# A gated linear recurrence in tiles of 128 rows: the masked pairs of a tile as one block-diagonal product per head

## The chip, the core and the metric

The kernel runs on one core of one Trainium2 chip. Its metric is the device time in microseconds, taken as the median of the runs shown. All times of instructions below come from one profiled execution. TensorE is called PE, VectorE DVE, ScalarE ACT, GpSimd POOL and SyncE SP.

## The reference

One decoder layer over 1024 tokens and 16 meta tokens, width 1024: a joint input projection, sparse attention, an HGRN2 recurrence, a gated merge with an output projection, a top-4-of-32 mixture of experts, and a final norm. The change touches the recurrence alone:

```python
def hgrn2_chunk(state, inp):
    q, kk, v, logf = inp
    b = jnp.cumsum(logf, axis=2)
    mask = jnp.tril(jnp.ones((C, C), dtype=bool))
    ...
    scores = jnp.einsum('bhtd,bhtsd,bhsd->bhts', q, decay, kk)
    o = jnp.einsum('bhts,bhse->bhte', scores, v) + jnp.einsum('bhtd,bhde->bhte', q * jnp.exp(b), state)
    new_state = (jnp.exp(b_last[:, :, 0, :])[..., None] * state
                 + jnp.einsum('bhsd,bhse->bhde', kk * jnp.exp(b_last - b), v))
    return new_state, o
```

There are 4 heads of 128 by 128. An output row is the sum of what the state gives and of what the earlier rows of its own chunk give through masked scores.

## The kernel before

The program runs stages one after the other, with a barrier between them: projection, attention, recurrence with merge and router logits (`stage_recur`), routing, experts, combination. `stage_recur` takes the sequence in 9 tiles of 128 rows, and each tile in 4 blocks of 32 rows (`BL`, `NB4`). A block is a chunk of the recurrence: the pairs (row t, earlier row s) are formed inside a block of 32 alone, and what lies before the block comes through the state.

The stage is a software pipeline of 12 turns t. In turn t the recurrence's inputs of tile t are prepared (`forget`, `running_sum`, `scale`), the recurrence of tile t-1 is computed, tile t-3 is merged (two branch products, mix, output product) and tile t-4 is normed and routed. Each engine's order is written out by hand in the loop over t at the end of its block and is strictly in order. A turn begins here with the transposes of `turn(i)` on PE. Turns 1 and 2 have a recurrence but no merge (they split weights on ACT and DVE instead), turn 3 has a merge but no norm, turns 4 to 9 have all, turns 10 and 11 have no recurrence.

For one tile of the recurrence PE does this in order:

- `pairs(i)`: per block j and head h a product of 32 rows by 32 into the bank `ps_o` (L1542). Block j lands on partitions 32j to 32j+31, columns 32h to 32h+31.
- `outer(i, j)`: 4 products with 32 contracted rows, giving k^T v of block j in `ps_s[:, j % 2]` (L1562). It waits until the state update of block j-2 has read that bank.
- `outputs(i, j)`: for each head a product of the scaled queries of block j with the state (128 contracted rows, 32 output rows, 128 columns, L1575), and directly after it the product of the masked pairs of the block with the values, added to the same place of `ps_o` (32 contracted rows, 32 output rows, L1577). It waits for the state that block j-1 left (`s_s`).

The order on PE within turns 4 to 9 is: `turn`, `turn_attention`, `pairs`, `turn_recurrence`, `turn_keys`, first branch product (24 matmuls of 512 columns, L1609), `outer` 0 and 1, `outputs` 0, `outer` 2, `outputs` 1, second branch product (L1609), `turn_xn` twice and `route` (L1582, L1645), `outer` 3, `outputs` 2 and 3, `turn_mix` twice (L1582), output product (48 matmuls, L1629). Every fp32 product is issued as two passes, each with a weight load of its own, so that the trace has two records for each `pe.matmul` of fp32; a transpose has one.

DVE turns `ps_o` into the tile `at` in `mask(i)`: a clamp (L1235) and a multiplication with the triangular mask `cmask` (L1237), both on 128 partitions with 4 times 32 columns. It then does the second half of the branch transposes (`branch_lo`, L1302), the running sum (L1243), `gate_attention`, the state updates of blocks 0 and 1 (`states`, L1262), the norm, `gate_recurrence` (L1312, L1315), the state updates of blocks 2 and 3, `bias`, `mix_lo`, `normalize` and `scale`. ACT's `statistics` reads `ps_o` (L1466) once `outputs(i, 3)` is done. POOL zeroes the first state at the start of the stage; `s_st0` tells that this is done. SP loads the next tile's `v` after `outputs(i, 3)`.

Of the kernel before, what the change touches and what calls it, by code (L numbers as in the profile page):

```python
# [11 lines left out]
ALU = mybir.AluOpType  # L12
# [3 lines left out]
P = 128  # L16
# [22 lines left out]
HG_HEADS, HG_D = 4, 128  # L39
# [914 lines left out]
BL = 32  # L954
NB4 = P // BL
# [3 lines left out]
def stage_recur(nc, io, scr, ident, lg):  # L959
    used = []  # L960
    with ExitStack() as ctx:
        def sb(name, shape, dt=F32):
            return ctx.enter_context(nc.sbuf_tensor(name, shape, dt))

        def banks(name, n):
            return ctx.enter_context(nc.psum_tensor(name, [P, n, 512], F32))

        def sem(name):
            used.append(ctx.enter_context(nc.semaphore(name)))
            return used[-1]  # L970
# [10 lines left out]
        cmask = sb("g_cmask", [P, HG_HEADS, BL])  # L981
        qf = sb("g_qf", [P, 2 * HGW])
        v = sb("g_v", [P, HGW])
# [13 lines left out]
        qs = sb("g_qs", [P, HGW])  # L997
        ks = sb("g_ks", [P, HGW])
        kst = sb("g_kst", [P, HGW])
        at = sb("g_at", [P, HG_HEADS, BL])  # L1000
        state = sb("g_state", [P, NB4, HGW])
        sq4 = sb("g_sq", [P, HG_HEADS, P], F16)
        st4 = sb("g_st4", [P, 4, HG_HEADS])
# [20 lines left out]
        ps_q, ps_fk, ps_o, ps_t = (banks(n, 1)[:, 0, :] for n in ("g_ps_q", "g_ps_fk", "g_ps_o", "m_ps_t"))  # L1024
# [15 lines left out]
        s_st0 = sem("g_state_zeroed")  # L1040
# [14 lines left out]
        s_at = sem("g_masked_ready")  # L1055
# [42 lines left out]
        def blocks(ap):  # L1098
            return ap.rearrange("p (c t) -> p c t", t=BL)

        def tile_in(t):
            return t if 0 <= t < NT else None

        def recurred(t):
            return t - 1 if 0 <= t - 1 < NT else None

        def merged(t):
            return t - 3 if 0 <= t - 3 < OT else None

        def normed(t):  # L1110
            return t - 4 if 0 <= t - 4 < OT else None

        def rows_of(m):
            return slice(m * P, (m + 1) * P)

        def rows_in(m):
            return slice((m + 1) * P, (m + 2) * P)
# [48 lines left out]
        @block.gpsimd  # L1166
        def _(pool):
            pool.memset(ones[:, :], 1.0).then_inc(s_cst, 1)
            pool.memset(cmask[:, :, :], 0.0).then_inc(s_cst, 1)
            pool.memset(state[:, 0, :], 0.0).then_inc(s_st0, 1)  # L1170
            pool.wait_ge(s_cst, 2)
            pool.memset(blocks(ones[:, :])[:, :, 0:1], 0.0).then_inc(s_cst, 1)
            for j in range(NB4):
                pool.wait_ge(s_cst, 3 + j)

                pool.affine_select(out=cmask[BL * j:BL * (j + 1), :, :], in_=cmask[BL * j:BL * (j + 1), :, :],
                                   compare_op=ALU.is_gt, fill=1.0, base=0, pattern=[[0, HG_HEADS], [-1, BL]],
                                   channel_multiplier=1).then_inc(s_cst, 1)
            for t in range(2, TURNS):
                m, x, n = merged(t), normed(t), merged(t + 1)  # L1180
                if n is not None:
                    if n:
                        pool.wait_ge(s_bt, 2 * n - 1)
                    pool.dma_start(br[:, :], scr["att"][rows_in(n), :]).then_inc(s_br, 16)
                    if n:
                        pool.wait_ge(s_mix, n)
                    else:
                        pool.wait_ge(s_wlo, WROWS)
                    pool.dma_start(gate, scr["proj"][rows_in(n), C_GA:IN_COLS].rearrange("p (g c) -> p g c", g=2)
                                   ).then_inc(s_gate, 16)  # L1190
                if x is not None:
                    pool.wait_ge(s_xs, x + 1)
                    pool.dma_start(scr["xn"][rows_of(x), :], xs[:, :, :].rearrange("p c d -> p (c d)")).then_inc(s_xns, 16)
                if m is not None:
                    pool.wait_ge(s_h2, m + 1)
                if n is not None:
                    pool.dma_start(hin, scr["h"][rows_in(n), :]).then_inc(s_hin, 16)
                if m is not None:
                    pool.dma_start(scr["h2"][rows_of(m), :], h2).then_inc(s_h2s, 16)
            pool.wait_ge(s_h2s, 16 * OT)  # L1200
            pool.wait_ge(s_xns, 16 * OT)

        @block.vector
        def _(dve):
            ch = Chain(dve, s_dv)
# [26 lines left out]

            def mask(i):
                dve.wait_ge(s_a, i + 1)
                ch.link(dve.tensor_scalar(at[:, :, :], ps_o[:, 0:HG_HEADS * BL].rearrange("p (h t) -> p h t", t=BL),  # L1235
                                          -BIG, BIG, ALU.max, ALU.min))
                dve.tensor_tensor(at[:, :, :], at[:, :, :], cmask[:, :, :], ALU.mult).then_inc(s_at, 1)  # L1237

            def running_sum(i):
                dve.wait_ge(s_lf, i + 1)  # L1240
# [10 lines left out]
            def states(i, js):  # L1251
                dve.wait_ge(s_dec, i + 1)
                for j in js:

                    dve.wait_ge(s_ps, i * NB4 + (j + 1))
                    if j == 0:
                        dve.wait_ge(s_st0, 1)
                    if j == NB4 - 1:
                        dve.wait_ge(s_o, i * NB4 + 1)
                    for h in range(HG_HEADS):  # L1260
                        c = slice(h * P, (h + 1) * P)
                        last = dve.scalar_tensor_tensor(out=state[:, (j + 1) % NB4, c], in0=state[:, j, c],  # L1262
                                                        scalar=dec[:, h, j:j + 1], in1=ps_s[:, j % 2, c],
                                                        op0=ALU.mult, op1=ALU.add)
                    last.then_inc(s_s, 1)
                    dve.wait_ge(s_s, i * NB4 + (j + 1))
# [88 lines left out]
            for t in range(TURNS):  # L1355
                i, r, m, x = tile_in(t), recurred(t), merged(t), normed(t)
# [9 lines left out]
                if r is not None:  # L1366
                    mask(r)
# [6 lines left out]
                if r is not None:  # L1374
                    states(r, (0, 1))
# [4 lines left out]
                if r is not None:  # L1380
                    states(r, (2, 3))
# [134 lines left out]
        def _(pe):  # L1516
# [48 lines left out]
            def outputs(i, j):  # L1565
                if j == 0:
                    pe.wait_ge(s_at, i + 1)
                if 4 * i + j:
                    pe.wait_ge(s_s, 4 * i + j)
                else:  # L1570
                    pe.wait_ge(s_st0, 1)
                r = slice(BL * j, BL * (j + 1))
                for h in range(HG_HEADS):
                    c = slice(h * P, (h + 1) * P)
                    pe.matmul(ps_o[r, c], qs[:, h * P + j * BL:h * P + (j + 1) * BL], state[:, j, c],  # L1575
                              start=True, stop=False)
                    last = pe.matmul(ps_o[r, c], at[r, h, :], v[r, c], start=False, stop=True)  # L1577
                last.then_inc(s_o, 1)

            def turn_rows(src, c):  # L1580
# [67 lines left out]
            for t in range(TURNS):  # L1648
                i, r, m, x = tile_in(t), recurred(t), merged(t), normed(t)
# [12 lines left out]
                if r is not None:  # L1662
                    outer(r, 0)
                    outer(r, 1)
                    outputs(r, 0)
                    outer(r, 2)
                    outputs(r, 1)
# [6 lines left out]
                if r is not None:  # L1674
                    outer(r, 3)
                    outputs(r, 2)
                    outputs(r, 3)
# [976 lines left out]
```

## Time and profile before

| | |
|---|---|
| median of 3 runs | 2879.27 us (2878.48 to 2883.59) |
| the profiled execution, its own time | 2874.82 us |
| span of its trace | 2873.3 us |
| busy shares of the span | PE 85%, DVE 70%, ACT 52%, POOL 10% |
| `stage_recur`'s turns 1 to 9 | 931 to 1427 us of the span |

The busy shares are means over stages with different limits. The stage of the recurrence takes about a fifth of the span; the experts, which follow, take nearly half of it. In the trace, "128*32 128x32" behind a PE instruction gives the stationary operand's rows and columns and then the moving operand. The granted clock of PE is a share of 2.4 GHz.

### The profile page before, as it was taken

What the parts mean: (1) busy time and instruction counts of PE and PEld (TensorE: products, weight loads), DVE (VectorE), ACT (ScalarE), POOL (GpSimd) and SP (SyncE); (2) the same over time, 40 slices, a digit from 0 to 9 for tenths busy, and PEclk for the clock granted to TensorE, in tenths of its full rate; (3) what the DMA queues carried; (4) which work ended last, traced back from release to release, by engine and by line L of the source; (5) the groups of instructions that cost most, each with busy time, mean ns of one, the idle gap of its engine ahead of it and who ended that gap; (6) DMA issues with size and microseconds to landing.
All of it is one profiled execution on the core that took longest, in us unless ns stands there. A gap on an engine that the chain in (4) does not pass through costs nothing. (4 is left out here: it accounts for less than half of the span.)

```text
span 2873.3 us, 64272 instructions
## 1 busy us (share of the span) xinstructions
PE 2441.0 (85%) x26137; PEld 1916.3 (67%) x26137; DVE 2014.5 (70%) x2751; ACT 1480.3 (52%) x2077; POOL 296.8 (10%) x368
## 2 busy tenths in 40 slices
PE   6839998988995589999945999999999999999940
PEld 5725555544553344444425999999999999999940
DVE  4136899987852544434345888888888999999936
ACT  4033333332223323222204778778888899999831
POOL 0011000000000000000005111011100001000013
PEclk9959999999997578777866999999999999999975
DMA  5242543410002312121108999999999999999937
GB/s 187 79 146 69 159 132 98 117 45 37 30 30 103 116 43 79 56 77 48 55 23 269 333 331 320 325 343 337 349 352 357 367 399 398 399 401 405 391 143 278
DMA packets 169017, 590.79 MB, mean 206 GB/s; under 512 B 20304, under 2 KB 26072, under 8 KB 167832
## 3 DMA queue, kind: packets, MB, share of 16 engines
q1 hardware_dynamic: 135096, 472.96, 45.5%
q0 software_dynamic: 33760, 115.60, 11.9%
q8 instruction: 111, 1.82, 0.3%
q14 instruction: 50, 0.41, 0.0%
HBM read 508.28 MB, written 80.23 MB: 205 GB/s over the span
## 5 line engine op out<-in xcount | busy, mean ns | idle before, releaser
L2070 DVE SCALAR_TENSOR_TENSOR e_w<-e_raw,e_w 128x2048 f16<-128x2048 f32 x384 | 876.2, 2289 | 120.3 <-ACT e_w L2066 116.0
L2066 ACT ACTIVATE e_w<-e_raw 128x2048 f16<-128x2048 f32 x384 | 738.8, 1937 | 149.3 <-PE e_acc L2230 98.8
L2230 PE MATMUL e_acc<-e_xT,e_w 128*128 128x128 f16 (+2 forms) x12288 | 764.4, 224 | 5.6 <-ACT e_yT L2426 2.0
L2230 PEld LDWEIGHTS e_acc<-e_xT,e_w 128*128 128x128 f16 x12288 | 754.4, 98 | 7.8 <-DVE e_w L2070 2.3
L2230 PE MATMUL e_acc<-e_a,e_w 128*128 128x128 f16 (+2 forms) x6144 | 385.6, 225 | 3.7 <-DVE e_a L2326 3.7
L2230 PEld LDWEIGHTS e_acc<-e_a,e_w 128*128 128x128 f16 x6144 | 376.8, 98 | 3.8 <-DVE e_w L2070 3.8
L906 PE MATMUL a_ps_x<-a_fw,xnT 128*128 128x512 f16 x840 | 200.8, 381 | 0.0
L906 PE MATMUL a_ps_l<-a_fw,xnT 128*128 128x512 f16 x792 | 191.0, 384 | 9.6 <-ACT a_fst L786 9.6
L659 DVE MAX8 a_top<-a_score 128x8 f32<-128x272 f32 (+6 forms) x224 | 188.6, 842 | 5.8
L660 DVE MATCH_REPLACE8 a_score<-a_top,a_score 128x272 f32<-128x272 f32 (+6 forms) x224 | 184.9, 825 | 0.0
L906 PEld LDWEIGHTS a_ps_l<-a_fw,xnT 128*128 128x128 f16 x792 | 78.5, 102 | 94.4 <-issue 20.8
L906 PEld LDWEIGHTS a_ps_x<-a_fw,xnT 128*128 128x128 f16 x840 | 83.7, 102 | 82.5 <-issue 4.5
L778 ACT COPY a_pT<-a_ps_t 128x512 f32<-128x512 f32 (+3 forms) x112 | 55.3, 494 | 151.7 <-PE a_ps_t L879 151.7
L682 DVE CUSTOM_DVE_ANT_0 a_lg<-a_ps_l,a_drop 128x144 f32<-128x144 f32 (+7 forms) x64 | 49.5, 773 | 119.6 <-PE a_ps_l L869 106.6
L762 ACT ACTIVATE a_rel<-a_ps_x 128x144 f32<-128x144 f32 (+7 forms) x64 | 42.5, 664 | 148.2 <-PE a_ps_x L857 148.2
L2118 POOL DMA_INDIRECT e_xg<-scratch_xn,e_idx x44 | 86.4, 1963 | 172.2 <-DMA e_idx<-scratch_token 167.9
L1609 PE MATMUL m_ps_m<-m_w,m_brT 128*128 128x512 f16 x384 | 101.4, 428 | 1.5 <-DVE m_big L1308 1.5
L334 PE MATMUL p_acc<-p_wp,xnT 128*128 128x266 f16 x864 | 100.9, 278 | 0.0
L891 PEld LDWEIGHTS a_ps_o<-a_val,a_pT 128*128 128x128 f32 x704 | 89.8, 196 | 15.5 <-ACT a_pT L778 8.6
L568 POOL DMA_DIRECT2D scratch_proj<-a_fst x68 | 37.4, 550 | 584.3 <-ACT a_fst L786 572.9
L857 PE MATMUL a_ps_x<-a_ikT,a_iqT 128*128 128x512 f32 (+4 forms) x224 | 88.7, 517 | 8.8 <-ACT a_rel L762 6.8
L1629 PE MATMUL m_ps_m<-m_w,m_mixT 128*128 128x512 f16 x384 | 95.8, 415 | 0.0
(296 smaller groups left out, 2953.2 us busy)
## 6 DMA issues: line engine op xcount, KB each, us to landing
e_raw<-in_w_gate SPq DMA_DIRECT2D x128, 1024.0 KB, 8.3
e_raw<-in_w_up SPq DMA_DIRECT2D x128, 1024.0 KB, 7.1
e_raw<-in_w_down SPq DMA_DIRECT2D x128, 1024.0 KB, 8.1
scratch_y<-a_start SPq DMA_DIRECT2D x8, 2400.0 KB, 21.5
scratch_proj<-a_fst POOLq DMA_DIRECT2D x68, 256.0 KB, 2.3
a_fraw<-in_w_in POOLq DMA_DIRECT2D x16, 1024.0 KB, 5.9
m_big<-scratch_proj POOLq DMA_DIRECT2D x8, 1024.0 KB, 6.1
scratch_y<-e_yr POOLq DMA_DIRECT2D x16, 512.0 KB, 7.8
```

The source lines that it names most:

```text
L334: last = pe.matmul(acc[:, b, 0:CW], xnT[:, xp, k, t * P:(t + 1) * P], wp[:, u % 2, wq, k, :], start=(k == 0 and p == 0), stop=(k == KT - 1 ...
L659: ch.link(dve.max(top8[:, :], s))
L660: ch.link(dve.match_replace(s, top8[:, :], s, TAKEN))
L857: last = pe.matmul(ps_x[:, c // 512, 0:e - c], iqT[:, i % 2, h, :], ikT[:, FRONT + c:FRONT + e], start=True, stop=True)
L891: last = pe.matmul(ps_o[:, h * HD:(h + 1) * HD], pT[:, n % 2, t, :], val[:, t, v:v + HD], start=(t == 0), stop=(t == i))
L906: last = pe.matmul(fill_bank(u), xnT[:, xp, k, t * P:(t + 1) * P], fw[:, c % 2, wq, k, :], start=(k == 0 and p == 0), stop=(k == KT - 1 an ...
L1609: last = pe.matmul(ps_m[:, n, :], brT[:, j, xp, k, :], wsp[:, wq, KH * j + k, n * 512:(n + 1) * 512], start=(k == 0 and p == 0), stop=(k = ...
L1629: last = pe.matmul(ps_m[:, n, :], mixT[:, xp, k, :], wsp[:, wq, 2 * KH + k, n * 512:(n + 1) * 512], start=(k == 0 and p == 0), stop=(k == ...
L2066: act.activation(w[:, n % RING, 0, :, :], raw[:, n % RAW, :, :], ACT.Copy, scale=WS).then_inc(s_hi, 1)
L2070: dve.scalar_tensor_tensor(out=w[:, n % RING, 1, :, :].rearrange("p k f -> p (k f)"), in0=raw[:, n % RAW, :, :].rearrange("p k f -> p (k f ...
L2118: pool.indirect_dma_start(out=xg[0:h, a_, :], out_offset=None, in_=scr["xn"], in_offset=bass.IndirectOffsetOnAxis(ap=idx[0:h, a_:a_ + 1], ...
L2230: last = pe.matmul(bank[:, o:o + cap], w[:, n % RING, wp, k, f * P:(f + 1) * P], x[:, s * KPB + k, xp, 0:cap], start=first, stop=done)
```

## The change

The tile `at` becomes 128 by 128 per head, with the masked pairs of block j at rows and columns 32j to 32j+31 and zeros elsewhere, zeroed once by POOL. The product with the values is then taken once per head over all 128 rows, ahead of the four state products of block 0, with `start` on the first head's product alone. The state products add to what it left. The mask's multiplication is split in four, one for each block of 32 partitions, and the clamp goes to a tile `low` of its own. The waits on `s_st0` ask for 2 instead of 1.

```diff
-        at = sb("g_at", [P, HG_HEADS, BL])
+        low = sb("g_low", [P, HG_HEADS, BL])
+        at = sb("g_at", [P, HG_HEADS, P])
...
             pool.memset(state[:, 0, :], 0.0).then_inc(s_st0, 1)
+            pool.memset(at[:, :, :], 0.0).then_inc(s_st0, 1)
...
             def mask(i):
                 dve.wait_ge(s_a, i + 1)
-                ch.link(dve.tensor_scalar(at[:, :, :], ps_o[:, 0:HG_HEADS * BL].rearrange("p (h t) -> p h t", t=BL),
+                dve.wait_ge(s_st0, 2)
+                ch.link(dve.tensor_scalar(low[:, :, :], ps_o[:, 0:HG_HEADS * BL].rearrange("p (h t) -> p h t", t=BL),
                                           -BIG, BIG, ALU.max, ALU.min))
-                dve.tensor_tensor(at[:, :, :], at[:, :, :], cmask[:, :, :], ALU.mult).then_inc(s_at, 1)
+                for j in range(NB4):
+                    r = slice(BL * j, BL * (j + 1))
+                    last = dve.tensor_tensor(at[r, :, r], low[r, :, :], cmask[r, :, :], ALU.mult)
+                last.then_inc(s_at, 1)
...
             def outputs(i, j):
                 if j == 0:
                     pe.wait_ge(s_at, i + 1)
+                    for h in range(HG_HEADS):
+                        c = slice(h * P, (h + 1) * P)
+                        pe.matmul(ps_o[:, c], at[:, h, :], v[:, c], start=(h == 0), stop=False)
                 if 4 * i + j:
                     pe.wait_ge(s_s, 4 * i + j)
                 else:
-                    pe.wait_ge(s_st0, 1)
+                    pe.wait_ge(s_st0, 2)
                 r = slice(BL * j, BL * (j + 1))
                 for h in range(HG_HEADS):
                     c = slice(h * P, (h + 1) * P)
-                    pe.matmul(ps_o[r, c], qs[:, h * P + j * BL:h * P + (j + 1) * BL], state[:, j, c],
-                              start=True, stop=False)
-                    last = pe.matmul(ps_o[r, c], at[r, h, :], v[r, c], start=False, stop=True)
+                    last = pe.matmul(ps_o[r, c], qs[:, h * P + j * BL:h * P + (j + 1) * BL], state[:, j, c],
+                                     start=False, stop=(h == HG_HEADS - 1))
                 last.then_inc(s_o, 1)
```

## Rows read from the trace of the kernel before

**Rows 1.** The page: span, PE's busy row, PE's granted clock in 40 slices.

```profile
span 2873.3 us, 64272 instructions
...
PE 2441.0 (85%) x26137; PEld 1916.3 (67%) x26137; DVE 2014.5 (70%) x2751; ACT 1480.3 (52%) x2077; POOL 296.8 (10%) x368
...
PEclk9959999999997578777866999999999999999975
```

**Rows 2.** Busy time by stretch, for turns 3 and 5 from `turn` to `turn`.

```profile
core 0: us, PE busy (x) PEld busy (x) DVE busy (x) ACT busy (x) POOL busy (x), PEclk, DMA share, GB/s
...
1025.11:1073.90 48.79, 45.94 (x253) 24.00 (x254) 20.78 (x43) 12.50 (x26) 1.07 (x2) 0.84 0.16 49
...
1131.42:1189.16 57.74, 52.73 (x278) 26.88 (x277) 25.05 (x48) 15.02 (x32) 2.75 (x5) 0.79 0.21 69
```

**Rows 3.** Groups by line over 925 to 1415 us: records, busy us, mean ns.

```profile
L1577 PE MATMUL g_ps_o<-g_v,g_at 32*32 32x128 f32 x288 | 82.0, 380 | 0.0
L1575 PE MATMUL g_ps_o<-g_state,g_qs 128*32 128x128 f32 x288 | 81.3, 379 | 0.0
```

**Rows 4.** PE's work on `ps_o` behind the pairs, turns 1, 3, 5 and 8.

```profile
core 0: us, PE busy (x), PEclk, DMA share, GB/s
937.00:975.00 38.00, 18.23 (x64) 0.50 0.19 58
...
1036.00:1061.00 25.00, 12.61 (x64) 0.86 0.09 28
...
1137.00:1174.00 37.00, 15.45 (x64) 0.78 0.21 71
...
1318.00:1356.00 38.00, 16.57 (x64) 0.72 0.15 46
```

**Rows 5.** PE in order of time, pass by pass, `outputs` 0 and `outputs` 1 of turn 5.

```profile
1145.54 0.27 PE L1575 MATMUL g_ps_o<-g_state,g_qs 128*32 128x128 f32 x1
1145.74 0.29 PE L1577 MATMUL g_ps_o<-g_v,g_at 32*32 32x128 f32 x1
...
1145.87 0.27 PE L1577 MATMUL g_ps_o<-g_v,g_at 32*32 32x128 f32 x1
...
1150.83 0.42 PE L1577 MATMUL g_ps_o<-g_v,g_at 32*32 32x128 f32 x1
1151.18 0.42 PE L1575 MATMUL g_ps_o<-g_state,g_qs 128*32 128x128 f32 x1
...
1151.39 0.42 PE L1575 MATMUL g_ps_o<-g_state,g_qs 128*32 128x128 f32 x1
```

**Rows 6.** PE in order of time: runs of one shape, turns 4 and 5.

```profile
1079.37 5.34 PE L1609 MATMUL m_ps_m<-m_w,m_brT 128*128 128x512 f16 x24
...
1132.82 0.90 PE L1542 MATMUL g_ps_o<-g_qe,g_ke 128*32 128x32 f32 x32
...
1148.07 1.15 PE L1562 MATMUL g_ps_s<-g_v,g_kst 32*128 32x128 f32 x8
...
1153.43 6.77 PE L1609 MATMUL m_ps_m<-m_w,m_brT 128*128 128x512 f16 x24
...
1162.65 1.97 PE L1645 MATMUL m_ps_t<-m_wr,m_xT 128*128 128x32 f32 x16 [0.68 <-ACT m_xT L1461]
```

**Rows 7.** Four stretches of turn 5, columns as in rows 2.

```profile
1143.80:1148.00 4.20, 4.20 (x33) 2.56 (x32) 3.99 (x10) 0.95 (x2) 0.00 (x0) 1.00 0.00 2
1150.00:1153.00 3.00, 3.00 (x12) 1.03 (x12) 0.73 (x1) 0.00 (x0) 0.00 (x0) 0.50 0.02 5
...
1156.50:1160.00 3.50, 3.50 (x18) 1.62 (x16) 0.00 (x0) 0.00 (x0) 0.00 (x0) 1.00 0.00 0
...
1166.70:1173.90 7.20, 7.20 (x27) 2.26 (x26) 0.41 (x2) 0.00 (x0) 0.00 (x0) 0.50 0.37 140
```

**Rows 8.** DVE and ACT in order of time, turns 1 and 5, with idle time before.

```profile
972.59 0.28 ACT L1466 ACTIVATE g_sq<-g_ps_o 128x128 f16<-128x128 f32 x1 [20.94 <-PE g_ps_o L1577]
...
1137.35 0.29 DVE L1237 TENSOR_TENSOR g_at<-g_at,g_cmask 128x128 f32<-128x128 f32 x1
...
1139.38 0.69 DVE L1302 TENSOR_TENSOR m_brT<-m_ps_t,m_brT 128x512 f16<-128x512 f32 x1 [1.74 <-ACT m_brT L1419]
...
1162.64 1.11 DVE L1262 SCALAR_TENSOR_TENSOR g_state<-g_state,g_dec,g_ps_s 128x128 f32<-128x128 f32 x4
```

More of the change, by code:

```diff
@@ L1256, in states @@
                     if j == 0:
-                        dve.wait_ge(s_st0, 1)
+                        dve.wait_ge(s_st0, 2)
                     if j == NB4 - 1:
```

## The prediction, made before the changed kernel was run

> **What bounds the kernel now.** I read the page first. PE is busy for 85% of the span, and its granted clock is below 9 tenths from slice 14 to slice 20, where the recurrence runs [rows 1]. The busy share alone says nothing about this stage, so I next read a turn by itself. From one `turn` to the next, turn 5 takes 57.74 us, PE is busy for 52.73 us of them and DVE for 25.05 us [rows 2]. PE's order there is written by hand and in sequence, and its few idle gaps are short hand-offs to ACT and DVE. So PE sets the length of turns 3 to 9. Turns 1 and 2 look different, but their long stretch of `outputs` is on the path too: ACT sat idle for 20.94 us until the last product of L1577, and only then could it begin the statistics [rows 8], on which `normalize`, `scale` and the next `turn` follow.
>
> The third view is what PE spends on `outputs`. The two lines have 288 records each and together 163 us of busy time [rows 3], but matmul records overlap, so I take the merged time: 18.23 us in turn 1 and in turn 2, 12.61 us in turn 3, and between 15.45 and 16.57 us in each of the six turns 4 to 9, about 16.0 [rows 4]. That is 145 us for 9 tiles with 64 passes each.
>
> The fourth view goes pass by pass, and the reader is to look at the starts. At full clock the second pass of a product starts 0.13 us after the first (1145.74 to 1145.87), but the first pass of the next product, which has another shape, starts 0.20 us after the last one (1145.54 to 1145.74). At half clock the same two distances are 0.21 us (1151.18 to 1151.39) and 0.35 us (1150.83 to 1151.18) [rows 5]. The shape changes with every product: 128 by 32, 32 by 32, and back. Where the shape stays, runs go without that gap: 8 passes of L1562 take 1.15 us including the last one's tail, 32 small passes of L1542 take 0.90 us [rows 6]. So 0.07 us (full) or 0.14 us (half) of each product is what the change of shape costs, and a tile has 32 such changes.
>
> The fifth view is the clock. In 1143.8 to 1148 PE has the full 2.4 GHz. In 1150 to 1153, with no idle time at all but after alternating products, it has 1.2 GHz, after the dense branch product it has 2.4 GHz again, and through `outputs` 2 and 3 it has 1.2 GHz once more [rows 7]. The branch product behind `outputs` 1 pays for the first fall: 6.77 us for 24 matmuls that take 5.34 us at the full clock [rows 6].
>
> **The change, part by part.** Removed: 16 small products per tile, 32 passes. Added: 4 products of 128 by 128, 8 passes. The trace has no such product in this stage. Its nearest rows are L1562, which loads 128 columns and moves 128 at 0.135 us a pass (1.15 us less a tail of some 0.15, over 7.5), and L1645, with a full 128 by 128 weight tile, at 0.12 us a pass [rows 6]. The bounds are 0.12 and 0.20 us at full clock. I take 0.13, the value of its neighbours. The 16 state products stay, but now four follow each other in one shape, so their passes go at 0.13 or 0.21 us instead of alternating with 0.20 or 0.35. Bounds: as L1542 shows, nothing stands outside such a run, and at worst every pass keeps the gap.
>
> A tile then has 40 passes and few changes of shape: into and out of the full products, and out of each run of state products. `outputs` 0 is 16 passes and two changes: 2.3 us at full clock, 3.7 us at half. `outputs` 1 is 8 passes and one change: 1.1 or 1.9 us. `outputs` 2 and 3 are 16 passes and one change: 2.2 or 3.5 us. A tile costs 5.6 us at full and 9.1 us at half clock, where 64 passes in 32 pairs cost 32 x 0.333 = 10.7 us and 32 x 0.563 = 18.0 us.
>
> Turns 1 and 2: all `outputs` run at half clock and are set apart by `outer` products with 32 rows, so I leave the clock at half: 18.0 - 9.1 = 9.0 us saved each, 18 us together. Everything behind waits for the statistics and comes forward with them.
>
> Turn 3: 12.6 us become 5.6 us, and the second branch product, now behind dense products, runs at full clock and saves about 1.2 us. But here no norm stands between that branch product and `outer` 3. The state of block 2 needs DVE's L1312 and L1315 first; in turn 5 these and the update end 3.55 us after the branch product (1160.20 to 1163.75) [rows 6, 8]. PE will be there after `outer` 3 and `outputs` 2, 2.2 us, and wait 1.4 us. Net 6.8 us.
>
> Turns 4 to 9: `outputs` 0 and 1 at full clock, 3.4 us. Between the second branch product and `outputs` 2 stand the two norm transposes with their gaps and the router's small products, which the change does not touch, and after them the clock fell before. I therefore take `outputs` 2 and 3 near half clock, 3.3 us. That gives 6.7 us against 16.0, 9.3 us saved, and the branch product saves 1.4 us (6.77 to 5.34). What follows (`turn_mix`, output product) I leave as it was. The state of block 2 is hidden here by the norm's transposes and the router, which take PE over 4 us. `bias`, for which `turn_mix` waits, ends some 0.7 us before PE gets there. Saved: 10.7 us a turn, 64 us for six.
>
> DVE's mask: one multiplication of 0.29 us becomes four on 32 partitions with 128 elements each. The trace shows none; from below each costs nothing beyond a quarter of the old one, from above 0.29 us, so the mask is 0 to 0.9 us longer. I take 0.8. In turns 4 to 9 DVE sat idle for 1.74 us behind the mask, until ACT's part [rows 8], which hides it, and the product that needs `at` comes 8 us later. In turns 1 and 2 it moves the running sum and the first state by half a microsecond, behind which PE now has 3.7 us of `outputs` 0 before it needs them. Without that cover it would be 9 x 0.8 = 7 us. The second zeroing by POOL is one memset more at the head of the stage, before turn 0's first products; half a microsecond at most, and hidden by the loads. No DMA is added or moved; those that hang on `outputs` (the next `v`, the weights behind it on SP) come forward with it.
>
> Sum: 18 + 6.8 + 64.2 = 89 us. The profiled execution took 2874.8 us and would take 2786; the median of the runs shown is 4.5 us above it, so I forecast 2879.3 - 89 = **2790 us**. Its own range, 2778 to 2802, takes the neighbours' clock 12 us better or worse.
>
> **A rule against this change.** Records show passes of one shape 0.13 us apart although each has its own weight load, so that load lies beside the pass before [rows 5]. The Trainium skill ("TensorE: Matmul & The Clock Gate", section on packing small matmuls) says that a weight load overlaps matmuls in flight only when it goes to another row group. State products and full products take all row groups, so by that rule each load would stand outside; the trace disagrees, since the two passes within a state product do overlap. It is kept as a rival below.
>
> **The rivals.**
>
> - The gap is paid by every pass with all rows, not by the change of shape. Then 40 passes cost 0.20 or 0.35 us: 8.0 or 14.0 us a tile. Turns 1 and 2 save 4 each, turn 3 saves 3, the others, half at each level, 5 each: 41 us, **2838 us**. Against it: the passes at 0.13 us within a product and L1542's 0.028 us [rows 5, 6]. This is the case that the skill's rule would give.
> - The clock does not follow. The `outputs` of turns 4 to 9 lie 72% at half clock now ((16.0 - 10.7) / 7.3). With the same shares they cost 7.9 us, save 8.1 us, and the branch product saves nothing: 49 + 18 + 5 = 72 us, **2807 us**. For it: the changed kernel adds no work. Against it: the clock fell in alternating products and rose in dense ones, both without idle time [rows 7]. The skill's same page (section on why this matters for kernels) lets the clock fall at idle gaps; by that rule alone it would be this case, since no gap is removed.
> - The clock also holds through `outputs` 2 and 3. Then those cost 2.2 us, and `turn_mix` and the output product some 2 to 3 us less: 4 us more in six turns, **2766 us**. Against it: the norm's gaps are as they were.
> - Slower: all state products now add onto what a product over the whole bank wrote, and each pass waits until the one before has been written. It costs its whole record, 0.42 us [rows 5]: 360 x 0.42 = 151 us against 145, and with the mask uncovered 7 us more: **2892 us**. It decides from 0.40 us a pass (145 / 360). Against it: the two passes of a product add to one place 0.13 us apart.
> - Nothing gained, because another engine holds the turn: **2879 us**. DVE is busy for 25 of 57.7 us [rows 2], so it would have to be a chain of waits that I overlook.
>
> **How the numbers follow.** Chances: the forecast 0.65, the clock not following 0.13, the clock better 0.08, the gap on every pass 0.08, nothing gained 0.04, slower 0.02. A range of 2764 to 2812 us holds the first three and leaves out 0.14 with the last three. 0.2% of the median is 5.8 us, about what can be told from no change; faster by more 0.94, within 0.04, slower 0.02.
>
> **What would show it.** Passes of L1575 in one run 0.13 us apart at full clock, `outputs` near 6.7 us in turns 4 to 9 and 9.1 in turns 1 and 2, full clock from `outer` 0 to the end of the second branch product, a wait of PE for the state in turn 3, none at `mask`. It is wrong if the state products keep 0.20 us, if 1.2 GHz is granted in `outputs` 1, or if PE waits for `bias` or a state update in turns 4 to 9.

## The result, and the profile after

The changed kernel takes 2758.35 us (median of 4 runs, 2746.8 to 2761.01) against 2878.88 us, a ratio of 0.957 with a 95% interval of 0.9552 to 0.9587: 120.5 us less. The forecast was 2790 us in a range of 2764 to 2812, so the gain was 31 us larger than forecast and the time lies 6 us below the range.

The page of the changed kernel, the three lines that answer to [rows 1]:

```profile
span 2754.5 us, 63868 instructions
...
PE 2321.4 (84%) x25921; PEld 1897.9 (69%) x25921; DVE 2022.2 (73%) x2778; ACT 1480.5 (54%) x2077; POOL 298.6 (11%) x369
...
PEclk9959999999999579899759999999999999999975
```

PE lost 216 instructions, 24 passes in each of 9 tiles, and 120 us of busy time. The span fell by 118.8 us, all of it in turns 0 to 9, whose length from `turn` to `turn` went from 513 to 394 us. DVE was busy for 8 us more, which lengthened nothing. The clock's digits show where to look: before, ten slices in a row stood at 5 to 8 tenths in the middle; now five do, and they stand among nines.

Turns 2 to 6 of the changed kernel, from `turn` to `turn`, with columns as in [rows 2]:

```profile
965.52:999.67 34.15, 15.48 (x116) 13.15 (x117) 21.94 (x45) 14.54 (x27) 1.07 (x2) 0.65 0.43 147
...
999.67:1040.14 40.47, 35.73 (x229) 22.02 (x230) 21.61 (x46) 12.51 (x26) 1.07 (x2) 0.96 0.19 59
1040.14:1083.30 43.16, 38.15 (x253) 23.99 (x252) 25.82 (x51) 15.02 (x32) 2.74 (x5) 0.96 0.28 92
...
1083.30:1128.23 44.93, 39.92 (x254) 24.80 (x253) 25.92 (x51) 15.02 (x32) 2.74 (x5) 0.92 0.27 88
1128.23:1175.61 47.38, 42.37 (x253) 26.26 (x252) 25.91 (x51) 15.02 (x32) 2.74 (x5) 0.86 0.26 84
```

Turn 3 went from 48.79 to 40.47 us and turn 5 from 57.74 to 44.93 us [rows 2]. The column after POOL's is the granted clock: 0.79 before in turn 5, 0.92 now. Turns with the same work take 43.16, 44.93 or 47.38 us, and the shorter ones are those with the higher clock.

PE in order of time in turn 4 of the changed kernel. L1568 is `outer`, L1576 the new product, L1584 the state products, L1617 and L1637 the branch and the output product:

```profile
1052.52 1.16 PE L1576 MATMUL g_ps_o<-g_v,g_at 128*128 128x128 f32 x8
1053.61 1.06 PE L1584 MATMUL g_ps_o<-g_state,g_qs 128*32 128x128 f32 x8
1054.60 1.15 PE L1568 MATMUL g_ps_s<-g_v,g_kst 32*128 32x128 f32 x8
1055.68 1.06 PE L1584 MATMUL g_ps_o<-g_state,g_qs 128*32 128x128 f32 x8
1056.68 5.35 PE L1617 MATMUL m_ps_m<-m_w,m_brT 128*128 128x512 f16 x24
...
1067.46 2.53 PE L1584 MATMUL g_ps_o<-g_state,g_qs 128*32 128x128 f32 x16
...
1072.94 10.52 PE L1637 MATMUL m_ps_m<-m_w,m_mixT 128*128 128x512 f16 x48
```

Read the starts. Eight state passes take 0.99 us to the next line (1053.61 to 1054.60), which includes one change of shape. The sixteen of `outputs` 2 and 3 hold a surprise, which turn 6 shows best, since they run at 1.2 GHz there throughout. The first line below is that stretch, the other two are two moments of PE in it:

```profile
1157.60:1160.40 2.80, 2.80 (x18) 2.03 (x17) 1.31 (x5) 0.00 (x0) 0.00 (x0) 0.50 0.91 341
...
1158.07 0.63 PE L1584 MATMUL g_ps_o<-g_state,g_qs 128*32 128x128 f32 x2
...
1158.92 0.64 PE L1584 MATMUL g_ps_o<-g_state,g_qs 128*32 128x128 f32 x4
```

Two passes in a row take 0.63 us, and a moment later four take 0.64 us: the first four passes of `outputs` 3 start within 0.01 us of the last four of `outputs` 2. The two have one shape and write to different rows and columns of `ps_o`. The sixteen passes thus take the time of twelve, 2.71 us at half clock (1157.64 to 1160.35). This happens in turns 1, 2 and 4 to 9, and never in the kernel before. No run isolates what lets them start together.

The clock of two stretches of turn 4, and of the middle of `outputs` 0 and of what follows in turn 1:

```profile
1055.00:1060.00 5.00, 5.00 (x31) 2.91 (x31) 2.81 (x3) 0.00 (x0) 0.00 (x0) 1.00 0.00 0
...
1070.70:1083.00 12.30, 10.89 (x53) 5.09 (x52) 5.94 (x10) 4.04 (x14) 0.00 (x0) 0.98 0.14 42
...
951.00:953.90 2.90, 2.90 (x14) 2.53 (x14) 1.81 (x7) 1.87 (x4) 0.00 (x0) 0.50 0.00 0
954.00:958.00 4.00, 4.00 (x29) 3.21 (x26) 1.12 (x4) 0.00 (x0) 0.00 (x0) 0.86 0.00 0
```

In turn 4 the output product now runs at the full clock (its stretch has 0.98), 10.36 us to the next `turn` where six such turns took 12.0 us on the mean before. In turn 1 the clock rises inside the recurrence, right after `outputs` 0; before it stayed at 1.2 GHz throughout, 0.50 in [rows 4].

### The profile page after: what moved, and what is told of

Read it like the earlier page. It is cut to its first block and busy times, and to the rows that moved or that the text cites. A ratio compares the mean times of both kernels' runs of the same rounds, so it can differ in the third digit from the quotient of the medians.

```text
span 2754.5 us, 63868 instructions
## 1 busy us (share of the span) xinstructions
PE 2321.4 (84%) x25921; PEld 1897.9 (69%) x25921; DVE 2022.2 (73%) x2778; ACT 1480.5 (54%) x2077; POOL 298.6 (11%) x369
## 5 line engine op out<-in xcount | busy, mean ns | idle before, releaser
L334 PEld LDWEIGHTS p_acc<-p_wp,xnT 128*128 128x128 f16 x864 | 84.9, 98 | 15.0
L891 PE MATMUL a_ps_o<-a_val,a_pT 128*128 128x64 f32 x704 | 90.1, 279 | 4.9 <-ACT a_pT L778 4.9
```

The lines of the kernel that those rows point to most:

```text
L334: last = pe.matmul(acc[:, b, 0:CW], xnT[:, xp, k, t * P:(t + 1) * P], wp[:, u % 2, wq, k, :], start=(k == 0 and p == 0), stop=(k == KT - 1 ...
L891: last = pe.matmul(ps_o[:, h * HD:(h + 1) * HD], pT[:, n % 2, t, :], val[:, t, v:v + HD], start=(t == 0), stop=(t == i))
```

## The experiments

Two theories stand against each other. The first is the prediction's: the time went into changes of shape between successive products, and the clock that alternating products were granted. The second: each small product costs its third of a microsecond, and the change gained because there are fewer of them.

**The order inside a block alone.** The kernel before, with the four state products of a block ahead of its four products of the pairs.

```diff
                 for h in range(HG_HEADS):
                     c = slice(h * P, (h + 1) * P)
                     pe.matmul(ps_o[r, c], qs[:, h * P + j * BL:h * P + (j + 1) * BL], state[:, j, c],
-                              start=True, stop=False)
-                    last = pe.matmul(ps_o[r, c], at[r, h, :], v[r, c], start=False, stop=True)
+                              start=(h == 0), stop=False)
+                for h in range(HG_HEADS):
+                    c = slice(h * P, (h + 1) * P)
+                    last = pe.matmul(ps_o[r, c], at[r, h, :], v[r, c], start=False, stop=(h == HG_HEADS - 1))
```

> The kernel before, with the order inside a block changed alone: the four state products first, then the four products of the masked pairs. All 64 passes of a tile stay, in their old shapes, but a tile has 8 changes of shape instead of 32. If the change of shape is what costs: 64 passes at 0.124 us and 8 changes at 0.07 us are 8.5 us at full clock (before 10.7), 64 at 0.213 us and 8 at 0.14 us are 14.8 us at half clock (before 18.0); 2 to 3 us a tile and little help for the clock, since half the passes still have 32 rows: 2850 us, 2840 to 2860. If each product costs 0.33 us whatever stands beside it (the number of products is what counts): no change, 2879 us. If the clock is what counts and not the gaps: the outputs of turn 1 stay at half clock, and the gain is the 3.2 us of each of turns 1 and 2 alone.

It took 2829.44 us against 2878.3 (ratio 0.9823, 0.9786 to 0.986): 49 us less with not one product fewer. The second theory falls, and so does my size: I expected 29 us. The trace of this kernel, turn 4, `outer` 2, the two groups of `outputs` 1 and the branch product:

```profile
1078.23 1.16 PE L1562 MATMUL g_ps_s<-g_v,g_kst 32*128 32x128 f32 x8
1079.32 1.06 PE L1575 MATMUL g_ps_o<-g_state,g_qs 128*32 128x128 f32 x8
1080.31 1.06 PE L1579 MATMUL g_ps_o<-g_v,g_at 32*32 32x128 f32 x8
1081.29 5.36 PE L1611 MATMUL m_ps_m<-m_w,m_brT 128*128 128x512 f16 x24
```

Sixteen passes take 1.97 us at the full clock, where they took 2.67 us alternating. The clock stayed up through the second branch product, which I had not counted. But in turn 1 it did not rise:

```profile
944.50:958.00 13.50, 11.04 (x51) 8.71 (x52) 7.53 (x18) 4.49 (x7) 0.00 (x0) 0.50 0.02 6
```

Turns 1 and 2 are the clean part, since the recurrence has the same 1.2 GHz in both kernels there: 46.68 us became 43.52 in turn 2. That is 3.2 us, where 24 saved changes of 0.14 us are 3.4.

**DVE's and POOL's side alone.** PE's products are those of before and read the diagonal blocks of the new tile.

```diff
-                    last = pe.matmul(ps_o[r, c], at[r, h, :], v[r, c], start=False, stop=True)
+                    last = pe.matmul(ps_o[r, c], at[r, h, r], v[r, c], start=False, stop=True)
```

> The DVE and POOL side of the change alone: clamp into a tile of its own, four multiplications on 32 partitions into the block-diagonal tile, zeroed once. PE's products are the 32 small alternating ones of the kernel before, reading the diagonal blocks. If DVE's three more instructions are hidden behind the waits for ACT: 2879 us, within 3 us. If they lie on the path: 0.8 us in each of 9 turns, 2886 us.

It took 2876.13 us against 2878.3 (ratio 0.9997, 0.9979 to 1.0014): no difference. DVE in turn 5 of this kernel:

```profile
1137.54 1.17 DVE L1242 TENSOR_TENSOR g_at<-g_low,g_cmask 32x128 f32<-32x128 f32 x4
1139.55 0.69 DVE L1308 TENSOR_TENSOR m_brT<-m_ps_t,m_brT 128x512 f16<-128x512 f32 x1 [0.84 <-ACT m_brT L1425]
```

The four multiplications take 1.17 us, 0.9 us more than the one of before, and the idle time behind them shrank from 1.74 [rows 8] to 0.84 us. The cover held, with half of it used.

**All products in one shape, none saved.** The order and the 64 passes of before, but the product of the pairs takes all 128 rows of the zero-padded tile.

```diff
-                    last = pe.matmul(ps_o[r, c], at[r, h, :], v[r, c], start=False, stop=True)
+                    last = pe.matmul(ps_o[r, c], at[:, h, r], v[:, c], start=False, stop=True)
```

> The order and the number of products of the kernel before (a state product, then a product of the pairs, 32 a tile, 64 passes), but each product of the pairs takes a 128 by 32 block column of the zero-padded tile and all 128 rows of the values, so that every product in outputs has the shape 128 by 32. No change of shape, all rows in use, no pass saved. If the change of shape is what costs and the clock follows dense products: 64 passes at 0.124 us are 7.9 us at full clock, outputs of turns 4 to 9 near 8.5 us instead of 15.8, of turns 1 and 2 near 9 to 10 instead of 18, and the second branch product at full clock: 2790 us, 2775 to 2805. If the clock does not follow: 2840 us. If the number of products is what counts: 2879 us.

It took 2772.71 us (ratio 0.9627, 0.959 to 0.9665): 106 of the change's 120 us without one pass less, and 4 times the arithmetic in the products of the pairs. It is 17 us below what I expected, and 2 us outside that range. Its passes in `outputs` 1 of turn 4, and that turn as a whole:

```profile
1064.80 0.38 PE L1583 MATMUL g_ps_o<-g_v,g_at 128*32 128x128 f32 x2
1065.02 0.38 PE L1581 MATMUL g_ps_o<-g_state,g_qs 128*32 128x128 f32 x2
1065.24 0.38 PE L1583 MATMUL g_ps_o<-g_v,g_at 128*32 128x128 f32 x2
```

```profile
1047.54:1094.95 47.41, 42.40 (x277) 27.25 (x276) 25.92 (x51) 15.02 (x32) 2.75 (x5) 0.93 0.27 84
```

A product of two passes takes 0.22 us, against 0.333 us where the shape changed with each [rows 5]. So a change of shape costs 0.115 us at the full clock, and a pass in a run 0.109 us. My 0.13 us was a second pass directly behind a change; it still carries some 0.02 us of it.

**The full products alternating with the state products.** The changed kernel, with the heads' full products between the state products of block 0.

```diff
                 for h in range(HG_HEADS):
                     c = slice(h * P, (h + 1) * P)
+                    if j == 0:
+                        pe.matmul(ps_o[:, c], at[:, h, :], v[:, c], start=(h == 0), stop=False)
                     last = pe.matmul(ps_o[r, c], qs[:, h * P + j * BL:h * P + (j + 1) * BL], state[:, j, c],
```

> The changed kernel, with the four 128 by 128 products of a tile alternating with the four state products of block 0 instead of ahead of them. 40 passes as in the changed kernel, 6 more changes of shape a tile. If a change of shape costs 0.07 us at full clock: outputs 0 takes 2.5 us instead of 2.08, 4 us in all 9 tiles, 2762 us. If a change between two shapes that both use all 128 rows costs nothing: as the changed kernel, 2758 us; the starts of the passes in the trace decide, not the time.

One run gave 2781.09 us, some 20 us more than the changed kernel, where I expected 4 at most. The starts, turn 4:

```profile
1068.65 0.49 PE L1582 MATMUL g_ps_o<-g_v,g_at 128*128 128x128 f32 x2
1069.07 0.41 PE L1583 MATMUL g_ps_o<-g_state,g_qs 128*32 128x128 f32 x2
1069.41 0.49 PE L1582 MATMUL g_ps_o<-g_v,g_at 128*128 128x128 f32 x2
```

A pair takes 0.76 us here (1068.65 to 1069.41) and 0.755 on the mean of the four. In the middle of a run the changed kernel's passes start 0.112 us (full product) and 0.109 us (state product) apart, which is 0.44 us for four. The two changes in a pair thus cost 0.31 us, 0.16 us each, although both shapes take all rows: it is the change of shape that costs, not the number of rows. `outputs` 0 went from 2.08 to 3.02 us in the seven tiles at full clock and from 3.85 to 5.17 us in the two at half clock, 9.2 us in all. At half clock a change between these shapes thus costs 0.22 us. The rest goes with the clock, which stayed down through the recurrence of turns 1 and 2 and from `outer` 3 on in turns 4 to 8. With one run, the total is rough.

**The changed kernel again.**

> The changed kernel once more, on the chip and beside the runs of the kernel before that the next three kernels have, so that they can be held against it: 2758 us, ratio 0.957.

It took 2759.93 us (ratio 0.9576, 0.955 to 0.9601). Its trace is a second execution of the same program. Turns 2 and 4:

```profile
963.42:1000.20 36.78, 19.22 (x116) 15.76 (x117) 21.94 (x45) 14.54 (x27) 1.07 (x2) 0.55 0.41 142
1040.67:1087.96 47.29, 42.28 (x254) 26.37 (x253) 25.91 (x51) 15.01 (x32) 2.75 (x5) 0.86 0.26 84
```

The same instructions took 34.15 and 43.16 us in the execution shown above, where the clock was 0.65 and 0.96. Here it is 0.55 and 0.86. This is the clock's share by itself: 2.6 us in turn 2, 4.1 us in turn 4. In this execution the recurrence of turn 2 stays at half clock, the case that I had forecast, and the turn saves 9.9 us against the forecast 9.0. Its `outputs` take 8.4 us instead of 9.1, since `outputs` 2 and 3 overlap here too.

**`outer` 3 in the norm's gaps.** In turns 4 to 9 of the changed kernel, two heads behind each of the norm's transposes.

```diff
                 if x is not None:
                     turn_xn(x, 0)
+                    if split:
+                        outer(r, 3, range(0, 2))
                     turn_xn(x, 1)
+                    if split:
+                        outer(r, 3, range(2, 4))
                     route(x)
```

> The changed kernel with outer 3 of turns 4 to 9 cut in halves of two heads, one behind each of the two norm transposes, where PE waits 0.68 us for ACT. If PE's sequence sets the length of a turn, the 1.1 to 1.7 us of outer 3 go into 1.36 us of idle time less four changes of shape of 0.1 us: 0.7 to 1.2 us a turn, and the clock falls less before outputs 2 and 3: 5 to 10 us, 2751 us. If the turns are now held by DVE's or ACT's chain instead: no change, 2758 us.

It took 2744.68 us (0.9522, 0.9499 to 0.9546), 15 us less than the changed kernel beside it, more than forecast. Turn 4 of its profiled execution:

```profile
1038.50:1079.12 40.62, 36.88 (x254) 23.22 (x253) 25.83 (x51) 15.01 (x32) 2.74 (x5) 1.00 0.30 98
```

Here the clock is full for a whole turn. PE's idle time in it is 3.7 us instead of 5.0, so 1.3 of the 2.5 us that the turn lost (from 43.16) is filled idle time. The other 1.3 us is busy time: the clock's gain, less the added changes of shape. In turn 5 of the same execution the clock fell in `outputs` 2 and 3 all the same, which took 2.41 us against 1.46 in turn 4.

**And the keys earlier.** `turn_keys(r)` ahead of `turn_recurrence(m)`, beside the edit above.

```diff
+                if r is not None:
+                    turn_keys(r)
                 if m is not None:
                     turn_recurrence(m)
-                if r is not None:
-                    turn_keys(r)
```

> The kernel of the run before, with the transposes of the keys ahead of those of the recurrence's result, for which PE waits 2.2 us in turns 4 to 8. They take 0.44 to 0.85 us in 7 turns: 3 to 6 us less than the run before, 2747 us; no change if the first branch product starts at the same time because it waits for DVE's second half anyway (DVE's part follows the mask).

It took 2747.52 us (0.9532, 0.9507 to 0.9557), not to be told from the run before. In its trace turn 4 begins with 5.0 us up to the branch product instead of 5.5, which is there, but in turns 4 to 6 the clock fell again, inside or right behind the router's products, with both gaps of the norm filled. The expected 3 to 6 us do not show.

**And `outputs` 3 between the transposes of the mix.**

```diff
                 if m is not None:
                     turn_mix(m, 0)
+                    if r is not None:
+                        outputs(r, 3)
                     turn_mix(m, 1)
```

> The kernel of the run before, with outputs 3 between the two transposes of the mix, where PE waits 1.4 us for ACT and DVE. In turns 4 to 9 it hides 1.0 to 1.2 us, in turn 3 it also takes the place of the 1.4 us wait for the state of block 2: 7 to 9 us less than the run before, 2739 us. If the bias, for which the first transpose of the mix waits, is late now (it had 0.7 us): 3 us less only.

It took 2731.39 us (0.9483, 0.946 to 0.9505), 16 us less than the run before, where I expected 7 to 9, and 28.5 us less than the changed kernel: the fastest version of this study. PE in turn 4:

```profile
1067.67 0.66 PE L1591 MATMUL m_ps_t<-ident,m_mix 128*128 128x128 f32 x4
1068.26 1.06 PE L1585 MATMUL g_ps_o<-g_state,g_qs 128*32 128x128 f32 x8
1069.74 0.66 PE L1591 MATMUL m_ps_t<-ident,m_mix 128*128 128x128 f32 x4 [0.42 <-DVE m_mixT L1326]
```

The wait of 1.41 us is down to 0.42 us with 1 us of work in it. In turn 5 of this execution the clock fell nevertheless. These are three stretches from the second half of `outer` 3 over the router to `outputs` 2:

```profile
1103.00:1105.00 2.00, 1.92 (x15) 1.44 (x13) 1.97 (x4) 0.69 (x2) 0.14 (x1) 1.00 0.00 0
1105.00:1107.00 2.00, 2.00 (x14) 2.00 (x13) 1.73 (x7) 0.00 (x0) 0.92 (x2) 0.63 0.60 82
1107.00:1109.00 2.00, 2.00 (x10) 1.33 (x10) 0.19 (x1) 0.00 (x0) 0.00 (x0) 0.50 0.86 254
```

PE was busy for 3.92 us of the 4 us up to 1107, and the clock fell from full to half. So the norm's gaps are not needed for the fall before `outputs` 2.

**The same order of work on the products of before.** This asks whether the idle gaps or the alternating products pull the clock down.

```diff
-                if m is not None:
-                    turn_recurrence(m)
                 if r is not None:
                     turn_keys(r)
+                if m is not None:
+                    turn_recurrence(m)
...
                     turn_mix(m, 0)
+                    if r is not None:
+                        outputs(r, 3)
                     turn_mix(m, 1)
```

> The kernel before, with its 32 small alternating products of a tile, and only PE's order changed: keys ahead of the recurrence's transposes, outer 3 in the norm's gaps, outputs 3 in the mix's gap. If idle gaps are what pulls the clock down, filling them keeps 2.4 GHz through the mix and the output product and the gain is that on the changed kernel or more (28 us and up): 2845 us. If the alternating products themselves pull it down: the clock still falls in outputs 1, 2 and 3, and the gain is the filled idle time alone, 1.1 us of outer 3, 0.5 to 0.9 us of keys and 1.4 us of outputs 3 a turn, 15 to 18 us: 2863 us.

It took 2844.78 us (0.9891, 0.9872 to 0.9909), 33 us less. The number is the one that I gave for the idle gaps, but the trace does not show what was to bring it. Turn 5, with three stretches of it: `outer` 2 with the start of `outputs` 1, the end of `outputs` 1 with the head of the second branch product, and the output product:

```profile
1120.81:1177.76 56.95, 55.22 (x277) 27.93 (x276) 24.96 (x48) 15.02 (x32) 2.75 (x5) 0.76 0.22 70
1136.00:1138.50 2.50, 2.50 (x12) 1.51 (x12) 2.36 (x3) 0.00 (x0) 0.00 (x0) 0.50 0.00 0
1140.50:1145.00 4.50, 4.50 (x14) 1.54 (x13) 0.00 (x0) 0.00 (x0) 0.00 (x0) 0.50 0.01 4
...
1164.50:1177.00 12.50, 12.50 (x49) 5.60 (x49) 5.25 (x9) 3.44 (x13) 0.00 (x0) 0.79 0.08 22
```

PE is busy for 55.2 of 56.95 us, and still the clock is down from `outer` 2 through `outputs` 1 without idle time, and down at the head of the output product, which takes 12.6 us here (10.4 at the full clock). So the clock falls behind alternating products with no gap beside them. Between the two traces turn 3 lost 4.8 us, and turns 4 to 9 lost 5.2 us each on the mean (the whole spans differ by 34 us): 1.7 us at norm, router and `outer` 3, 2.1 us at `outputs` 2 and 3 with the mix, 1.1 us at the head of the turn, where the first branch product now has the full clock (5.3 us, before 6.1 on the mean), and only 0.2 us at the output product, where the theory of the gaps wanted 1.6.

**The gaps, with the keys where they were.** The kernel with all gaps, less the move of the keys.

> The changed kernel with outer 3 in the norm's gaps and outputs 3 in the mix's gap, but the keys where they were. Moving the keys brought nothing in the runs before (2747.5 against 2744.7 us). If that holds: as the kernel with all gaps, 2731 us. If the keys' place is worth its idle time once the clock is steady: 3 to 6 us more, 2736 us.

It took 2736.83 us (0.9506, 0.9491 to 0.9522), beside another run of the kernel before than the 2731.39 us. By the ratios the intervals overlap; whether the keys' place is worth 3 to 6 us stays open.

## Why the prediction was too cautious, step by step

**What bounds the stage.** Right. PE's sequence set every turn; turns 1 to 9 lost 119.3 us and the span 118.8.

**The cost of a change of shape.** The mechanism was right, the size low. I took 0.07 us, the difference between a start distance of 0.20 and one of 0.13. The true pass is 0.109 us, so the change costs 0.115 us at full clock. At half clock 0.14 us and 0.213 us were right. The Trainium skill ("TensorEngine Tiling (Array Packing)", section on key properties) says that a change of the tiling mode drains the engine; by that rule the alternating products pay and a run does not, and the traces agree, with these numbers. The Trainium skill's rule on weight loads and row groups ("TensorE: Matmul & The Clock Gate", section on packing small matmuls) would have given the rival with a gap on every pass; the passes at 0.109 us with all rows in use speak against it.

**Turns 1 and 2.** Forecast 18 us, measured 26.0 (64.14 + 46.68 us from turn 0's `turn` to turn 3's, then 50.63 + 34.15). The step that failed is "I leave the clock at half". The clock rose inside the recurrence after `outputs` 0 in both turns of one execution and in one of two in the other, so part of the 26.0 us is the luck of the execution. Where it stayed down, the saving was 9.9 us and not 9.0: `outputs` 2 and 3 overlap, which the sum had as sixteen passes one after the other.

**Turn 3.** Forecast 6.8 us, measured 8.3. The wait for the state of block 2 was forecast at 1.4 us and came. In order of time, changed kernel:

```profile
1023.48 1.06 PE L1584 MATMUL g_ps_o<-g_state,g_qs 128*32 128x128 f32 x8
1026.15 1.06 PE L1584 MATMUL g_ps_o<-g_state,g_qs 128*32 128x128 f32 x8 [1.61 <-DVE g_state L1268]
```

The profile gives 1.61 us from the end of the last pass.

**Turns 4 to 9.** Forecast 64 us, measured 85.0 (353.4 to 268.4 us), 14.2 us a turn instead of 10.7. `outputs` fell from 15.8 to 5.7 us on the mean where I had 6.7, the second branch product from 6.7 to 5.2 as forecast. Two steps failed. The first is the price "`outputs` 2 and 3 near half clock, 3.3 us". They took 2.4 to 2.7 us, yet not by a better clock: turn 6 has 1.2 GHz throughout them and takes 2.71 us, where 16 passes at 0.213 us and a change of shape would be 3.5 us. Four of the sixteen passes ran beside four others. The second is that the prediction leaves `turn_mix` and the output product "as it was": together they took 13.9 us instead of 15.5. `outer` 2 and 3, norm and router gave another 0.9 us, and `outputs` 0 and 1 took 3.1 us, forecast 3.4. The clock did fall before or in `outputs` 2 in each of these turns, as forecast, but it came back sooner: in four of the six the output product had it in full. How far the norm's gaps take part in the fall is open. They are not needed for it, since it also came with them filled, but in turns 4, 6, 7 and 8 of the first kernel that filled them `outputs` 2 and 3 ran at full clock (1.46 us). No wait for `bias` or a state update came up in them.

**Mask, zeroing, DMA.** The mask is 0.9 us longer, forecast 0.8, and hidden. Nothing else showed.

**The rivals.** "The clock also holds" was the nearest, at 2766 us and a chance of 0.08. I had it only for turns 4 to 9. With 8 us from turns 1 and 2 it would have given 2758, but that would have been luck in part: the clock did not hold through `outputs` 2 and 3, which were short for another reason. "The clock does not follow", at 0.13, was the wrong neighbour to weigh more. Its sum has a slip: 5.6 us and 72% of the 3.5 us up to 9.1 are 8.1 us a tile and not 7.9, so the rival stood near 2809 us. The Trainium skill's rule on idle gaps ("TensorE: Matmul & The Clock Gate", section on why this matters for kernels) would have given this rival. The traces disagree, since the clock fell to 0.50 at 1136 to 1138.5 us of the kernel with the gaps filled on the old products, with PE busy for all 2.50 us. Both the grouped kernel, whose gain exceeds its saved changes of shape, and the one with all gaps filled on the old products show the clock following the kind of products and their order. What it reacts to was not isolated: the grouped kernel and the one in one shape differ by 57 us. Of these, 8 changes of 0.115 us in 9 tiles are 8 us; the rest goes mostly with the clock, but the two kernels differ in the changes of shape and in the rows in use at once, and no run here parts these.

## What to carry to other kernels

Before you shrink small products, look at the starts of successive passes: where the stationary shape alternates, group products of one shape or pad them with zeros to a common one; padding alone gave 106 of 120 us here. When a change makes a sequence dense, price the stretches behind it at the full clock too, and widen the range by what the clock costs in them, since one program is granted different clocks from one execution to the next. Then look at the short hand-off gaps: moving independent products into them gave another 28 us.

## What was not expected of the hardware

- A change of the stationary shape costs 0.115 us between 128 by 32 and 32 by 32 at full clock and 0.14 us at half clock, and 0.16 us between 128 by 128 and 128 by 32 at full clock and 0.22 us at half.
- An fp32 pass over 128 columns takes 0.112 us with a full 128 by 128 weight tile and 0.109 us with 128 by 32, in a run at full clock. The size of the weight tile hardly mattered here.
- Products of one shape that write to different output rows and columns can start side by side: 16 passes of 128 by 32 took 2.71 us at half clock, where 16 in a row would take 3.5 us.
- PE at 100% busy was granted 1.2 GHz in alternating products even with nearly all gaps filled. The changed kernel's turn 4 took 43.16 us in one execution and 47.29 us in another, with a granted clock of 0.96 and 0.86.
